# Half of the output projection over attention and convolution computed ahead of the delta-rule merges

### Which function is being tuned?

```python
conv_out_l = conformer_conv(gv_l, gg_l, *conv_args)                    # 256 of the 1024 mixed columns
o_gdn_l, _ = gdn_bidirectional(feats_c, feats_l, with_ctx_out)         # chunked delta rule, both directions
gdn_out_l = gdn_output(o_gdn_l, z_l, gdn_norm_g, x.dtype)              # 256 columns
attn_l, _ = gqa_attention(q_l, k_l, v_l, q_c, k_c, v_c, ...)           # 512 columns
x = x + g1_l * (jnp.concatenate([conv_out_l, gdn_out_l, attn_l], axis=-1) @ w_out)
# then RMSNorm and a mixture of experts on x (1024 tokens, 1024 columns, float32)
```

### Which lines change?

In the third stage, ahead of the merges, TensorE computes eight sums: output columns 0 to 511 of each of the eight token tiles, over the six blocks that are ready (convolution and attention). ScalarE loads the six weight blocks, evicts each sum, and GpSimd stores it in DRAM. The fourth stage loads the sums back (2 MB) and starts each of its eight sums of these columns with a product of the identity and the stored tile, in place of six products. The order of the 16 sums changes: first the right halves of tiles 0 to 3, then their left halves, then tile by tile.

```diff
+        early_dram = nc.dram_tensor("early_out", (L, 512), F32).ap()
 # third stage, GpSimd
+            def early_rows(t):
+                pool.wait_ge(s3_ey, t + 1)
+                nc.gpsimd.dma_start(early_dram[t * P:(t + 1) * P, :], early_y[t % 2]).then_inc(s3_est[t % 2], 16)
+
+            early_rows(0)
+            early_rows(1)
             pool.wait_ge(s3_L, TA)
             pool.wait_ge(s3_eg, 3)
             offdiagonal(0)
             offdiagonal(1)
+            for t in range(2, NT):
+                early_rows(t)
             for t in range(TA):
                 products(t)
 # third stage, ScalarE, after the decays
+            act.wait_ge(s3_G, TA)
+            act.wait_ge(s3_Q, NT)
+            act.wait_ge(s3_L, TA - 1)
+            for w, k in zip(early_w, EARLY_K):
+                act.dma_start(w, w_out[0, k * P:(k + 1) * P, 0:512]).then_inc(s3_ew, 16)
+
+            def early_sums(t):
+                act.wait_ge(s3_ep, t + 1)
+                if t >= 2:
+                    act.wait_ge(s3_est[t % 2], 16 * (t // 2))
+                nc.scalar.activation(early_y[t % 2], psum[:, EARLY_BANK[t], :], ACT.Copy).then_inc(s3_ey, 1)
...
+            early_sums(0)
+            early_sums(1)
             act.wait_ge(s3_base[0], 1)
             inverse_back(act, 0, 1)
+            early_sums(2)
+            early_sums(3)
             act.wait_ge(s3_back[0], 16 * 4 * SLOTS[0][1])
             act.wait_ge(s3_clear, 6)
             inverse_in(act, 0, 1)
+            for t in range(4, NT):
+                early_sums(t)
 # third stage, TensorE, between gram/spans and first(0)
+            pe.wait_ge(s3_ew, 16 * len(EARLY_K))
...
+            for t in range(NT):
+                if t >= 4:
+                    pe.wait_ge(s3_ey, t - 3)
+                for i, v in enumerate(early_mix):
+                    last = nc.tensor.matmul(psum[:, EARLY_BANK[t], :], v[:, t * P:(t + 1) * P], early_w[i],
+                                            start=i == 0, stop=i == len(EARLY_K) - 1)
+                last.then_inc(s3_ep, 1)
 # in first(t): the merges wait for the evictions
                 if t == 0:
-                    pe.wait_ge(s3_kqv, TA)
+                    pe.wait_ge(s3_ey, 6)
                     pe.wait_ge(s3_L, TA)
                 if t == 1:
+                    pe.wait_ge(s3_ey, NT)
 # fourth stage
+        ORDER4 = [(t, 1) for t in range(4)] + [(t, 0) for t in range(4)] + [(t, hh) for t in range(4, NT) for hh in range(2)]
+            sp.wait_ge(s4_v, 1)
+            sp.dma_start(early_in, early_dram.rearrange("(t p) n -> p t n", p=P)).then_inc(s4_early, 16)
+            def sums(n):
+
+                t, hh = ORDER4[n]
+                if hh:
+                    project(n, early_k)
+                else:
+                    nc.tensor.matmul(psum[:, 4 + n % 4, :], ident, early_in[:, t], start=True, stop=False)
...
             for n in range(2 * NT):
                 if n >= 4:
                     pe.wait_ge(s4_ev, n - 3)
-                    project(n, early_k)
+                    pe.wait_ge(s4_early, 16)
+                    sums(n)
                 project(n, late_k).then_inc(s4_mm, 1)
```

More of the change, by code:

```diff
@@ L1142, in trunk @@
         low_dram, inv_dram = low_h.ap(), inv_h.ap()
+        EARLY_K = (0, 1, 4, 5, 6, 7)
+        early_mix = [convT[:, 0], convT[:, 1]] + [attnT[:, k] for k in range(4)]
+        early_w = [at(kb, 512) for kb in (155, 157, 159, 161, 149, 163)]
+        early_y = at(167, 512), at(133, 512)
+        EARLY_BANK = (0, 1, 6, 7, 0, 1, 6, 7)
+        early_dram = nc.dram_tensor("early_out", (L, 512), F32).ap()
         third = ExitStack()
@@ L1159, in trunk @@
         s3_R32, s3_T0, s3_T1 = sems("R32 T0 T1")
+        s3_ew, s3_ep, s3_ey = sems("ew ep ey")
+        s3_est = [sem("s3_est0"), sem("s3_est1")]
         s3_kvb, s3_qg, s3_qgt, s3_w, s3_u, s3_wv, s3_uv, s3_qgv = sems("kvb qg qgt w u wv uv qgv")
@@ L1335, in _ @@
                     offdiagonal(t + 2)
+            pool.wait_ge(s3_est[0], 16 * (NT // 2))
+            pool.wait_ge(s3_est[1], 16 * (NT // 2))
         @b3.scalar
@@ L1399, in _ @@
                 decayed(t)
+            act.wait_ge(s3_G, TA)
[8 more added lines that the diff above has]
+                nc.scalar.activation(early_y[t % 2], psum[:, EARLY_BANK[t], :], ACT.Copy).then_inc(s3_ey, 1)
+            act.wait_ge(s3_PT, NT - 1)
+            act.wait_ge(s3_dlow, TA)
+            act.wait_ge(s3_dinc, NT)
+            early_sums(0)
+            early_sums(1)
             act.wait_ge(s3_base[0], 1)
             inverse_back(act, 0, 1)
+            early_sums(2)
+            early_sums(3)
             act.wait_ge(s3_back[0], 16 * 4 * SLOTS[0][1])
@@ L1691, in _ @@
                     spans(t + 2)
+            pe.wait_ge(s3_ew, 16 * len(EARLY_K))
+            pe.wait_ge(s3_kqv, TA)
+            pe.wait_ge(s3_E, TA)
+            for t in range(NT):
[5 more added lines that the diff above has]
+                last.then_inc(s3_ep, 1)
             def blocks(b, t, lhs, rhs, which=range(8)):
@@ L1788, in trunk @@
         xr = at(101, NT, D)
+        early_in = at(157, NT, 512)
+        ORDER4 = [(t, 1) for t in range(4)] + [(t, 0) for t in range(4)] + [(t, hh) for t in range(4, NT) for hh in range(2)]
+        BOTH4 = [max(ORDER4.index((t, hh)) for hh in range(2)) + 1 for t in range(NT)]
         def chunk_of(i, d):
@@ L1806, in trunk @@
         s4_v, s4_oss, s4_std, s4_y, s4_yt, s4_yv, s4_mm, s4_ev, s4_res = sems4("v oss std y yt yv mm ev res")
-        s4_ssq, s4_rms, s4_rrms, s4_xn = sems4("ssq rms rrms xn")
+        s4_ssq, s4_rms, s4_rrms, s4_xn, s4_early = sems4("ssq rms rrms xn early")
         @b4.sync
@@ L1867, in _ @@
             for t in range(NT):
-                act.wait_ge(s4_res, 2 * t + 2)
+                act.wait_ge(s4_res, BOTH4[t])
                 if t:
@@ L1937, in normalise @@
                 nc.vector.tensor_scalar(xn[t], x1[:, t], rstd[:, t:t + 1], None, ALU.mult).then_inc(s4_xn, 1)
-            for n in range(2 * NT):
-                t, hh = divmod(n, 2)
+            for n, (t, hh) in enumerate(ORDER4):
                 cols = slice(hh * 512, (hh + 1) * 512)
@@ L1945, in _ @@
                 nc.vector.tensor_tensor(x1[:, t, cols], x1[:, t, cols], xr[:, t, cols], ALU.add).then_inc(s4_res, 1)
-                if hh and t:
+                if t and n + 1 == BOTH4[t]:
                     normalise(t - 1)
@@ L1997, in _ @@
             mix = [convT[:, 0], convT[:, 1], gdnT[:, 0], gdnT[:, 1]] + [attnT[:, k] for k in range(4)]
-            early_k, late_k = (0, 1, 4, 5, 6, 7), (2, 3)
+            early_k, late_k = EARLY_K, (2, 3)
+            def sums(n):
[4 more added lines that the diff above has]
+                    nc.tensor.matmul(psum[:, 4 + n % 4, :], ident, early_in[:, t], start=True, stop=False)
             def project(n, ks):
-                t, hh = divmod(n, 2)
+                t, hh = ORDER4[n]
                 for k in ks:
```

### What did one profiled run look like?

How to read it: one execution, slowest core, us unless ns; L and a number is a source line. 1 busy time by engine, 2 the same in 40 slices (tenths; PEclk the granted TensorE clock), 3 DMA queues, 4 the chain that set the end, 5 groups by cost and what they waited for, 6 DMA issues and landing times. The chain is left out here.

```text
span 1727.7 us, 23000 instructions
## 1 busy us (share of the span) xinstructions
PE 1415.5 (82%) x9264; PEld 761.5 (44%) x9264; DVE 734.5 (43%) x1122; ACT 366.4 (21%) x731; POOL 383.1 (22%) x414
## 2 busy tenths in 40 slices
PE   3999999998989985509899996289986799998970
PEld 0634557475544543309796443233332333343330
DVE  2257575754565546838567324511110111111116
ACT  3201111123444444404411112011110001110102
POOL 0000002344566573813473000000000000000003
PEclk9999999998999996959989998589998899999995
DMA  9634200007920000260123002699999999999947
GB/s 365 225 122 147 85 0 0 1 1 266 348 73 1 1 0 9 69 58 4 16 100 111 1 0 103 272 429 427 427 426 428 428 365 415 427 427 427 428 171 303
DMA packets 108595, 341.49 MB, mean 198 GB/s; under 512 B 41630, under 2 KB 74557, under 8 KB 92356
## 3 DMA queue, kind: packets, MB, share of 16 engines
q1 hardware_dynamic: 90810, 307.52, 45.4%
q0 software_dynamic: 5472, 19.93, 3.0%
q10 hardware_dynamic: 12208, 12.59, 2.4%
HBM read 287.31 MB, written 52.70 MB: 197 GB/s over the span
## 5 line engine op out<-in xcount | busy, mean ns | idle before, releaser
L2597 PE MATMUL psum<-arena 128*32 128x512 f32 (+2 forms) x2256 | 460.3, 622 | 61.3 <-DMA arena<-in_expert_w_up 28.5
L2597 PEld LDWEIGHTS psum<-arena 128*32 128x32 f32 (+2 forms) x2256 | 165.6, 136 | 325.5 <-issue 322.4
L804 PE MATMUL psum<-arena 128*128 128x512 f32 (+1 forms) x416 | 166.2, 557 | 1.0 <-DVE arena L256 1.0
L899 POOL TENSOR_TENSOR arena<-arena 128x512 f32<-128x512 f32 x112 | 145.2, 1319 | 90.6 <-DVE arena L917 67.2
L2553 DVE TENSOR_TENSOR arena<-arena,psum 128x512 f32<-128x512 f32 x21 | 14.5, 688 | 339.7 <-PE psum L2597 339.7
L2478 POOL DMA_INDIRECT arena<-normed_rows,arena x22 | 20.8, 947 | 549.2 <-PE psum L2588 483.4
L381 DVE TENSOR_REDUCE q_hl<-psum 128x1 fp32r<-128x1280 f32 x64 | 94.6, 1478 | 73.2 <-PE psum L373 73.2
L804 PEld LDWEIGHTS psum<-arena 128*128 128x128 f32 x416 | 78.9, 193 | 87.9 <-issue 80.1
L2003 PE MATMUL psum<-arena 128*128 128x512 f32 x256 | 110.4, 593 | 1.7 <-ACT arena L1865 0.8
L966 ACT ACTIVATE arena<-psum 128x512 f32<-128x512 f32 x160 | 86.8, 598 | 79.2 <-PE psum L1013 79.1
L1698 PE MATMUL psum<-arena 64*64 64x64 f32 x1600 | 58.5, 232 | 52.8 <-DMA arena<-inverse_blocks 47.7
(11 more groups left out here) (384 smaller groups left out, 1794.3 us busy)
## 6 DMA issues: line engine op xcount, KB each, us to landing
arena<-in_expert_w_gate SPq DMA_DIRECT2D x34, 2048.0 KB, 34.2
arena<-in_expert_w_up SPq DMA_DIRECT2D x34, 2048.0 KB, 30.1
arena<-in_expert_w_down SPq DMA_DIRECT2D x34, 2048.0 KB, 32.0
expert_out<-small SPq DMA_DIRECT2D x1, 28672.0 KB, 87.0
arena<-in_mod_w SPq DMA_DIRECT2D x24, 1024.0 KB, 6.2
expert_out<-small ACTq DMA_DIRECT2D x21, 512.0 KB, 10.3
arena<-in_w_in SPq DMA_DIRECT2D x2, 3072.0 KB, 11.7
arena<-in_x SPq DMA_DIRECT2D x8, 512.0 KB, 13.8
```

The lines of the kernel that those rows point to most:

```text
L804: last = nc.tensor.matmul(b[:, 0:nt], w[:, k, i * P:(i + 1) * P], hT[:, k, t0:t0 + nt], **flags)
L899: nc.gpsimd.tensor_tensor(acc[:, p % 2, b], acc[:, p % 2, b], pT[:, order2(p, j, b) % 8], ALU.add).then_inc(s2_add, 1)
L2597: last = nc.tensor.matmul(psum[c:c + m, bank, :], lhs[:, k, c:c + m], w.rearrange("p (k f) -> p k f", k=n)[:, k, cols], start=k == 0, stop ...
```

### How long did it take before?

| | |
|---|---|
| time, median of 3 runs | 1729.08 us (1726.47 to 1729.55) |
| the profiled execution's own time | 1729.54 us |
| its span in the profile | 1727.7 us |
| TensorE busy | 1415.5 us, 82% of the span |
| VectorE busy | 734.5 us, 43% |
| ScalarE busy | 366.4 us, 21% |
| merges (L1698), first and last matmul | 773.6 and 859.4 us |
| projection (L2003), first and last matmul | 927.3 and 1039.6 us |
| load of x for the residual, 4096 KB | 15.1 us from issue to landing |

### What was expected?

The prediction took TensorE to bound the fourth stage's projection, and summed -33 + 1 + 7 + 1 - 4.5 = -28.5 us to a forecast of 1700.5 us, with a range of 1694 to 1709 us.

### What happened to the run time?

Change in run time: -1.5%.

| | before | after |
|---|---|---|
| time, median | 1728.78 us (4 runs) | 1703.47 us (4 runs, 1701.21 to 1703.69) |
| ratio, 95% interval | | 0.9853 [0.9840, 0.9866] |
| span in the profile | 1727.7 us | 1701.8 us |
| merges, first matmul | 773.6 us | 781.0 us |
| recurrence, first matmul | 866.1 us | 872.9 us |

The kernel became 25.3 us faster (1.5%). From the first to the last product the projection takes 78.0 us instead of 112.3 us, 34.3 us less. The merges start 7.4 us later; of that 1.0 us is back when the projection starts, and after the projection 2.0 us are lost again.

The account below looks back on a forecast made before the run.

Parts of the forecast that it names:

- 40 products off the projection, less VectorE's delays: Fourth stage's projection: 48 products out, 8 identity products in, 33 us off the path, 1 us given back for semaphore delays.
- merges start later: Third stage: early products overrun the hole, TensorE free 7 us late, plus perhaps 1 us for late evictions on ScalarE.
- clock at the start of the merges: Third stage's merges: starting at full clock, 172 records take 5.5 us instead of 10 us, 4.5 us back.
- after the projection: Experts, behind the projection: they follow it and shift with it, no term in the sum.
- The projection was bounded by TensorE: Fourth stage's projection: TensorE sets its time, since VectorE stands 72.0 us waiting for its sums.
- The price of a product: Fourth stage's projection on TensorE: 0.83 us at full clock, from 48 records, 24 products, in 20 us.
- The 1 us given back for short sums: Fourth stage's projection: VectorE's 2.1 us per sum against TensorE's 2.5 us for three products, with semaphore delays costing 1 us.
- The early products would start at 735.5 us and free TensorE at 780.5 us: Third stage's hole: after the weights land, 9 us at half clock do 5.4 products, the other 42.6 take 36 us.
- The 1 us put in for ScalarE's late evictions: Third stage, start of the merges: evictions of early sums on ScalarE run late and add perhaps 1 us.
- The delay of the inverses' transfers: Third stage, before the merges: contention may delay these transfers by some us, hidden behind the early products.
- The experts would only shift: Experts, after the projection: they move with its earlier end and neither gain nor lose time themselves.
- strongest way to a slower kernel: Third stage: weight load, held evictions and stores start merges over 30 us late, ending at 1735 us; chance of slower 0.03.

### Why was the prediction right, with one term of its sum too large by 3.5 us?

**The main cause of the 25.3 us is 40 products fewer in the projection, a stretch that TensorE bounds; moving them had a price of 7 us in the third stage.** The early work alone, with the projection left in full, made the kernel 0.41% slower (0.25% to 0.58%, about 7 us). The whole change makes it 1.47% faster. The projection half is the difference, 32.5 us, and the trace has it directly: 112.3 us became 78.0 us. It also goes with the number of products: with five of the 40 put back (seven tiles computed early instead of eight) the projection took 82.3 us, with ten put back (six tiles) 86.7 us.

The prediction was 1700.5 us (1694 to 1709), and 1703.5 us was measured: 25.3 us gained, 28.5 us forecast. By its terms, with the differences between the traces beside them:

| term | forecast | traces |
|---|---|---|
| 40 products off the projection, less VectorE's delays | -33 + 1 | -34.3 |
| merges start later | +7 and +1 | +7.4 |
| clock at the start of the merges; all that is won by the start of the projection | -4.5 | -1.0 |
| after the projection | 0 | +2.0 |
| sum | -28.5 | -25.9 (spans) |

Only the clock's term was off by more than 2.3 us. That the total is off by less than that one term is in part luck: the projection gave 2.3 us more than forecast and the merges' start cost 0.6 us less, which pays for most of the 3.5 us, and 2.0 us were lost where none was forecast.

**The projection was bounded by TensorE and stayed so.** Right. VectorE's wait for the sums fell from 72.0 us to 37.7 us, and TensorE stood 1.7 us before its full products in both kernels. The price of a product was taken as 0.83 us, from 48 records in a window of 20 us; the two traces give 34.3 us / 40 = 0.86 us. The weight loads of consecutive records give the better reading, one every 0.43 us and two to a product, here in the early products:

```profile
753.01 0.19 PEld L1739 LDWEIGHTS psum<-arena 128*128 128x128 f32 x1 [0.24 <-issue]
753.44 0.19 PEld L1739 LDWEIGHTS psum<-arena 128*128 128x128 f32 x1 [0.24 <-issue]
```

The 1 us given back for short sums did not come: the trace has no wait of TensorE for an eviction there. VectorE, with 2.1 us of work per sum, keeps pace with three products of 2.6 us.

**The early products would start at 735.5 us and free TensorE at 780.5 us.** Right within 1.2 us: they started at 736.7 us and the merges at 781.0 us. The clock was at half for the first six microseconds of them and not for nine: a weight load of theirs takes 0.34 us up to 742 us and 0.19 us from 742.7 us on. The 1 us put in for ScalarE's late evictions did not show: the first merge records are evicted 1.2 us after they start, as with the hole filled and no early sum to evict.

**The delay of the inverses' transfers would hide behind the products.** Right, but it was closer than the prediction took it. With the weight load alone added to the kernel before and no products, the merges started at 778.2 us, and with six of the eight tiles computed early TensorE stood 7.65 us for the inverses, which came at 778.6 us. Of the 7.4 us, then, nearly 5 us would be paid without the last products, and those of the eighth tile add only some 2.5 us. The times say the same: the load alone cost 6.6 us (4.2 to 9.0), which cannot be told from the 7 us of all the early work. That is why leaving the eighth tile out gained nothing: the merges began 2.6 us sooner, at 778.4 us, after a stand of 3.16 us, the clock was at half again, and five products came back to the projection; the ratio was 0.9856 instead of 0.9853.

**The merges would win 4.5 us by starting at full clock.** This is the step that failed, in size. It scaled the time by the rate of TensorE's records (172 in 10 us at 0.57, 500 in 16 us at full clock). But the first merge products are a chain that alternates with evictions, and these took as long at either clock. The first link of it, before (L1698, L1410) and after (L1748, L1449):

```profile
773.59 1.98 PE L1698 MATMUL psum<-arena 64*64 64x64 f32 x32 [45.18 <-DMA arena<-inverse_blocks]
775.60 1.20 ACT L1410 ACTIVATE arena<-psum 64x512 f32<-64x512 f32 x2 [48.03 <-PE psum L1698]
...
781.00 1.15 PE L1748 MATMUL psum<-arena 64*64 64x64 f32 x32
782.19 1.19 ACT L1449 ACTIVATE arena<-psum 64x512 f32<-64x512 f32 x2 [0.49 <-PE psum L1748]
```

With the hole of the kernel before (the 45 us in which TensorE waits for the inverses) filled by 50 products that nobody reads, the first tile's last step came 2.4 us sooner (10.6 us after the first merge instead of 13.0 us), and the whole kernel showed no measurable gain (ratio 0.9998, from 0.9987 to 1.0009). In the changed kernel it was 2.5 us, of which 0.6 us was left at the end of the merges; the other 0.4 us of the 1.0 us in the table came in the recurrence. Tile 8 took the rest: 0.8 us were gone when it began, and 1.0 us more over its next 125 records, which took 6.4 us instead of 5.4 us. So the recurrence starts 6.8 us late, where the prediction had the merges end 3 to 4 us late. Tile 8 waits for the second group of inverses:

```profile
PE psum L1748 <- DMA arena<-inverse_blocks: 3.4, 1, 3.4
```

In the kernel before this wait is 2.5 us (47.7 less the 45.2 of the long one). Behind it the granted clock was 0.70 over the ten microseconds from 841 us and 0.96 over the next ten, where the kernel before has 0.85 and 0.97 over the twenty from 833.6 us: some 6.8 us at half instead of 3.6 us. Why the clock stayed at half longer there is open.

**The experts would only shift.** Nearly. From the projection's last product to the experts' first matmul 0.6 us were lost; the first 64 records behind the projection took 9.9 us instead of 9.0 us, and the granted clock was 0.66 over the ten microseconds from 1013 us. This stretch is 89.3 to 91.7 us in the seven traces, so 0.6 us is within its scatter. From the experts' first matmul to the end it was 1.4 us more. Three kernels with identity products have 598.6 to 598.8 us from the experts' first matmul to the end, the kernel before and three with the full projection 597.2 to 598.2 us. No run took the 1.4 us apart; they stay open.

The weight load reaches the inversions by way of their transfers. From 728 to 736 us the DMA engines are busy 0.77 of the time in the changed kernel and 0.19 in the kernel before. In the changed kernel its six transfers take 4.9 us each from issue to landing and the 256 KB store of one triangular tile beside them 6.0 us, where the same store took 2.0 us before (the last row):

```profile
arena<-in_w_out ACTq DMA_DIRECT2D x6, 256.0 KB, 4.9
arena<-low_blocks SPq DMA_DIRECT2D x16, 8.0 KB
low_blocks<-arena SPq DMA_DIRECT2D x1, 256.0 KB, 6.0
...
low_blocks<-arena SPq DMA_DIRECT2D x2, 256.0 KB, 2.0
```

The Trainium skill, "DMA: Bandwidth & Descriptors", section "Queues, rings and completion order", says that each DMA engine takes turns between the queues that have work for it, a packet at a time. The traces agree in so far as the weights are on ScalarE's queue and the triangular blocks on SyncE's, and the latter still come 4 us late (a wait of 8.3 us against 4.1 us); the turns themselves no run here shows.

The prediction's strongest way to a slower kernel was a start of the merges over 30 us late by weights, held evictions and stores. The delays showed, but small: the inversions 3.5 us late, the next-to-last eviction after a wait of 5.0 us for a store, the reading back of the inverses from DRAM begun 3.5 us later than before, which is no more than the inversions' own delay.

### What carries over to other kernels?

Work moved into an idle stretch is paid there only as far as it outlasts or lengthens the stretch; its full price comes off the stage it leaves, if that engine bounded it. But an idle stretch has a cause, here a chain of small transfers, and the moved work's own load can lengthen that chain: 1.5 MB of weights by themselves moved the start of the merges by over 4 us and made the kernel 6.6 us slower. Before trimming the moved work to fit, look at the second bound just below: seven tiles instead of eight left TensorE standing until 778.4 us and gained nothing.

### What did the runs show of the hardware?

- A dense stretch of products keeps the clock up: with the hole of the kernel before filled by 50 products from 726.7 us on, it was granted 1.00 right through to the merges, where it had been 0.50. After a stand of 3.16 us (seven early tiles) the first 32 merge records took 1.97 us, as after the whole hole (1.98 us), against 1.15 us without a stand, and 1.15 us after a stand of 1.50 us with the hole filled. The Trainium skill, "TensorE: Matmul & The Clock Gate", section "Loop structure matters more than you think", shows a long DMA wait followed by products at the low clock; the trace of the kernel before agrees, with its wait of 45.2 us for the inverses.
- Full clock shortened the first merge tile from 13.0 us only to 10.5 us, 19%, though the granted clock over its first ten microseconds is 1.00 against 0.57: two of its evictions took 1.2 us at either clock.
- A queue of 8 KB transfers that VectorE waits for ended 4 us later with 1.5 MB on another queue (a wait of 8.55 us against 4.10 us, with that load alone added).
